# Turning the hidden values of an expert one step after their product instead of two

**Profiler page.** The page is one execution under the profiler, slowest core; times in us unless marked ns, Lnnn a source line. Parts: engine busy times, 40 slices in busy tenths (PEclk is TensorE's granted clock), DMA queues, the critical chain, the costliest instruction groups (busy, mean ns, idle before and its releaser), DMA issues.

```text
span 1452.2 us, 19666 instructions
## 1 busy us (share of the span) xinstructions
PE 1404.7 (97%) x7795; PEld 1158.6 (80%) x7795; DVE 1099.2 (76%) x1188; ACT 903.8 (62%) x997; POOL 52.2 (4%) x58
## 2 busy tenths in 40 slices
PE   7999999999999999999999999999999999999996
PEld 7989898999988999898776677677776777767774
DVE  7878655645446878665768898888988889888897
ACT  6746354544435756444557777777767678777885
POOL 0031000000000041000000000000000000000000
PEclk9999999999999999999899999999999999999999
DMA  8443452455555443444389999999999999999994
GB/s 320 147 144 117 146 174 92 169 185 192 175 189 192 147 142 116 154 174 166 118 320 404 384 365 400 392 386 387 355 406 392 382 391 354 408 396 379 385 387 165
DMA packets 54483, 388.41 MB, mean 267 GB/s; under 512 B 6000, under 2 KB 6256, under 8 KB 8176
## 3 DMA queue, kind: packets, MB, share of 16 engines
q1 hardware_dynamic: 53840, 384.98, 69.4%
q10 hardware_dynamic: 544, 2.10, 0.4%
HBM read 386.00 MB, written 1.05 MB: 267 GB/s over the span
## 4 chain that ended last, share of the span: by engine, by line
issue 52%; PE 44%; DVE 2%; DMA 1%; ACT 0%; POOL 0%; POOLq 0%; DVEq 0%; ACTq 0%
PE pb L1201 12%; PE pb L1203 12%; PE pb L1202 12%; PE pb L1349 1%; PE pb L1431 1%; PE pb L1451 1%; DMA arena<-in_mem 1%; PE pb L1182 1%; DVE xTl L1853 1%; DVE wlo L1804 0%; DMA h<-in_x 0%; PE pb L1441 0%; PE pb L1408 0%; PE pb L1407 0%; PE pb L1300 0%
## 5 line engine op out<-in xcount | busy, mean ns | idle before, releaser
L1883 DVE TENSOR_TENSOR wlo<-raw,whi 128x2048 fp32r<-128x2048 f32 x134 | 303.7, 2283 | 52.5 <-ACT whi L782 52.3
L1804 DVE TENSOR_TENSOR wlo<-raw,whi 128x2048 fp32r<-128x2048 f32 (+1 forms) x101 | 225.9, 2246 | 132.6 <-ACT whi L714 132.3
L782 ACT ACTIVATE whi<-raw 128x2048 fp32r<-128x2048 f32 x134 | 254.4, 1915 | 83.5 <-PE pb L1203 41.9
L714 ACT ACTIVATE whi<-raw 128x2048 fp32r<-128x2048 f32 (+1 forms) x101 | 190.0, 1884 | 172.0 <-PE pb L1203 163.3
L1201 PE MATMUL pb<-xTh,whi 128*128 128x256 f32 x736 | 210.2, 286 | 2.3 <-DVE xTl L1841 1.2
L1203 PE MATMUL pb<-xTh,wlo 128*128 128x256 f32 x736 | 208.2, 283 | 0.0
L1202 PE MATMUL pb<-xTl,whi 128*128 128x256 f32 x736 | 208.2, 283 | 0.0
L1883 DVE TENSOR_TENSOR kvXr<-kvX,whi 128x2048 fp32r<-128x2048 f32 x65 | 147.7, 2282 | 30.1 <-ACT whi L782 30.0
L782 ACT ACTIVATE whi<-kvX 128x2048 fp32r<-128x2048 f32 x65 | 123.7, 1914 | 45.9 <-PE pb L1203 21.7
L1657 PE MATMUL pb<-whi,xg 128*128 128x512 f32 x352 | 143.4, 407 | 1.3 <-DVE wlo L1883 0.7
L1201 PEld LDWEIGHTS pb<-xTh,whi 128*128 128x128 f32 x736 | 141.1, 192 | 4.2 <-issue 2.4
(11 more groups left out here) (410 smaller groups left out, 2816.7 us busy)
## 6 DMA issues: line engine op xcount, KB each, us to landing
raw<-in_ffn_w SPq DMA_DIRECT2D x184, 1024.0 KB, 7.3
kvX<-in_ffn_w SPq DMA_DIRECT2D x76, 1024.0 KB, 7.5
raw<-in_lin_w SPq DMA_DIRECT2D x64, 1024.0 KB, 4.9
arena<-in_ffn_w SPq DMA_DIRECT2D x37, 1024.0 KB, 7.5
raw<-in_lin_w SPq DMA_DIRECT2D x4, 536.0 KB, 5.4
arena<-in_mem ACTq DMA_DIRECT2D x2, 1024.0 KB, 8.6
h<-in_x SPq DMA_DIRECT2D x1, 1024.0 KB, 5.0
out<-xn SPq DMA_DIRECT2D x2, 512.0 KB, 3.1
```

What stands on the lines that cost most here:

```text
L714: nc.scalar.activation(whi[:, m % HRING, c], raw[:, m % RING, c], ACT.Copy).then_inc(hi_ready, 1)
L782: nc.scalar.activation(whi[:, split_no(p, n) % HRING, :], xraw_slots[slot], ACT.Copy).then_inc(hi_ready, 1)
L1804: V.tensor_tensor(wlo[:, m % RING, c], raw[:, m % RING, c], whi[:, m % HRING, c].bitcast(F32), ALU.subtract).then_inc(lo_ready, 1)
L1883: V.tensor_tensor(xlo_slots[slot], xraw_slots[slot], whi[:, split_no(p, n) % HRING, :].bitcast(F32), ALU.subtract).then_inc(lo_ready, 1)
```

**Old kernel.**

- median of 3 runs: 1454.23 us (1450.98 to 1454.89)
- profiled execution, its own time: 1454.23 us
- profiled execution, span: 1452.2 us
- TensorE (PE) busy: 1404.7 us, 97%
- VectorE (DVE) busy: 1099.2 us, 76%
- ScalarE (ACT) busy: 903.8 us, 62%
- bytes moved: 388.41 MB, mean 267 GB/s

**Task.**

```python
def swiglu(x, w1, w2):
    gate, up = jnp.split(x @ w1, 2, axis=-1)
    return (jax.nn.silu(gate) * up) @ w2          # 1024 -> 2 x 2816 -> 1024

def moe_ffn(x, router_w, w1, w2):                 # cut
    ...
    top_logit, top_idx = lax.top_k(logits, TOP_K)
    gates = jax.nn.softmax(top_logit, axis=-1)
    ...                                           # rows sorted by expert
    yb = lax.map(expert_group, (xb, blk_expert)).reshape(cap, d)
    yb = yb * slot_gate[:, None].astype(yb.dtype)
    return jnp.zeros_like(xt).at[slot_tok].add(yb)
```

**Change tried.** The turn of unit u - 2, the copy of its high part and the making of its low part are done for unit u - 1 instead, in the same places of the step, for both experts. Two waits of VectorE, which kept the gated product of unit u from overwriting the buffer of unit u - 2 before its turn, go. The buffers of the gated product stay two deep.

```diff
@@ ScalarE, the loop over steps
-                        if 2 <= u <= NF // 2 + 1:
-                            hidden_hi(i, u - 2)
+                        if 1 <= u <= NF // 2:
+                            hidden_hi(i, u - 1)
...
-                        if 2 <= u <= NF // 2 + 1:
-                            light_hidden_hi(i, u - 2)
+                        if 1 <= u <= NF // 2:
+                            light_hidden_hi(i, u - 1)
@@ TensorE, the loop over steps
                             second_product("H", i, u - NF // 2).then_inc(w_used, 1)
-                        if 2 <= u <= NF // 2 + 1:
-                            turn_hidden(i, u - 2)
+                        if 1 <= u <= NF // 2:
+                            turn_hidden(i, u - 1)
...
                             second_product("L", i, u - NF // 2).then_inc(w_used, 1)
-                        if 2 <= u <= NF // 2 + 1:
-                            turn_light(i, u - 2)
+                        if 1 <= u <= NF // 2:
+                            turn_light(i, u - 1)
@@ VectorE
                 def light_gated(i, j):
-                    if p or i or j >= 2:
-                        dve.wait_ge(lhid_turned, pair_no(p, i, j) - 2)
                     dve.wait_ge(lsilu_ready, pair_no(p, i, j))
...
                         if u < NF // 2:
-                            if p or i or u >= 2:
-                                dve.wait_ge(hid_turned, pair_no(p, i, u) - 2)
                             dve.wait_ge(silu_ready, full_no(p, i, u))
...
-                        if 2 <= u <= NF // 2 + 1:
-                            hidden_lo(i, u - 2)
+                        if 1 <= u <= NF // 2:
+                            hidden_lo(i, u - 1)
...
-                        if 2 <= u <= NF // 2 + 1:
-                            light_hidden_lo(i, u - 2)
+                        if 1 <= u <= NF // 2:
+                            light_hidden_lo(i, u - 1)
```

**Estimate beforehand.** The prediction took TensorE (671 of 690 us busy) and DMA (share 0.98) as both close to full in the expert stage; of 19 us of new waits about a quarter counts, 1454.2 + 5 = 1459 us, range 1450 to 1471.

**Outcome.** Run time went up by 1.6%.

With the change the kernel takes 1477.65 us (median of 4 runs, 1472.2 to 1478.58) beside 1454.56 us of the kernel before; the ratio is 1.0156, with a 95% interval of 1.0127 to 1.0186. It is slower, and the time lies above the predicted range of 1450 to 1471 us.

The account below looks back on a forecast made before the run.

Parts of the forecast that it names:

- the light turn would wait, and the heavy one not: Expert stage: the light turn needs the gated product VectorE makes in the same step; for the heavy, a light product lies between.
- the two waits of VectorE for turns: VectorE's waits for turns that the order has long met; removed by the change and counted as nothing.
- The size of the new waits: TensorE at light turns: half of the 44 wait about 0.85 us each, 22 x 0.85 = 19 us.
- The 0.85 us: TensorE's wait in the steps at 970.65 and 1004.67 us, where VectorE's gated product ends at 971.47 and 1005.52.
- the 8.5 us that the prediction named: TensorE's waits for a split on VectorE, placed by the prediction at the start of second products.
- only a quarter of the new waits would reach the end: Expert stage: of 19 us of new waits about a quarter, 5 us, lengthens the kernel, as transfers are queued ahead.
- A DMA share of 0.98: DMA engines in the expert stage, called close to full at once with TensorE, busy 671 of 690 us.
- new waits would replace waits for splits: TensorE: part of the new waits replaces waits for splits, one reason to let only 5 us reach the end.
- The prediction's way to a faster kernel: First steps of second products: split waits shorten by up to 8.5 us, DMA hides new waits, 1448 us; faster: 0.13.

**Why the prediction was right in direction and too small.**

The main cause of the slowdown: in 24 of the 44 light turns TensorE waits for the light expert's gated product, which VectorE makes, 34.2 us in all, since the turn now stands in the same step in which VectorE makes the product, instead of in the step behind it. That wait added alone to the kernel before, with all work in its old place, took 1472.71 us beside 1449.83 (ratio 1.0170); the change with the light turn half a step later, so that the product is ready, took 1447.95 us (ratio 0.9991).

Steps are named here by the unit of the heavy expert (H unit): 0 to 10 are its first products, 11 to 21 its second ones, and the light expert is three units behind.

Point by point:

- That the light turn would wait, and the heavy one not: right. The heavy half of the change alone took 1449.84 us beside 1450.14, the light half alone 1473.50. Between a heavy gated product and its turn lie a light product and the next heavy one. The light gated product is made in the very step of its turn, and there VectorE makes it behind a split of 2.29 us.
- That the two waits of VectorE for turns, which the change removes, are worth nothing: right. The heavy half alone drops one and the change with the later light turn drops both; neither differs from the kernel before.
- The size of the new waits, put at 22 turns of 0.85 us, 19 us: too small, and this step failed. There were 24 waits of 1.4 us in the mean (34.2 / 24). The 0.85 us was read from two steps in which both experts are in first products, and that is what such steps showed (0.80 to 0.86 us in H units 7 and 10). That the count came near is luck: only 8 of the 24 waits lie in steps of that kind. The four steps of each pair in which the heavy expert is in second products and the light one still in first products were not read, and there the waits were 2.0 (1.2 in the last pair), 1.1, 1.1 and 2.9 us. In these steps the heavy part is short on TensorE and VectorE is behind: in the kernel before TensorE already waited there for splits, 13.2 us at second products; the 8.5 us that the prediction named are the waits for one of three buffers, 0.9 us of them at first products.
- That only a quarter of the new waits would reach the end, as the transfers are nearly full: wrong, and this step failed most. The expert stage grew by 23.2 us with 34.2 us of waits, of which a quarter would be 8.6 us. A DMA share of 0.98 was taken for a bound. The queue's own waits show that transfers start when TensorE frees their slots. In the kernel before, over its whole span (queue, line, waited for: us, times, longest):

```profile
SPq L610 <- PE pb L1203: 335.4, 102, 24.9
SPq L610 <- PE pb L1658: 135.5, 88, 2.0
SPq L610 <- PE pb L1660: 82.5, 28, 3.1
```

  Of the first line 281.6 us lie between 740 and 1440 us. So a TensorE that is late makes the transfers late too: the DMA share fell from 0.98 to 0.96 and the rate from 385 to 373 GB/s. With TensorE given 16.7 us of needless transposes and no wait, 10.9 us reached the end, and the missing 5.8 us are the idle time at second products that the longer turns took up.
- That new waits would replace waits for splits: right, by 12.1 us (13.2 to 1.1 us ahead of second products), and another 2.9 us of light turns waiting for an earlier low part went too. 34.2 - 12.1 - 2.9 = 19.2 us is what is new on TensorE. The prediction's way to a faster kernel, a gain of up to 8.5 us from fewer waits for splits, thus came about only as a change of name: the same lateness of VectorE is met at the turn instead of at the product behind it.
- What the prediction didn't have: once in each of the four pairs TensorE's clock fell to half at one of the new waits. It is told below and comes to some 8 us. With the 19.2 us that makes 27, 4 us above the 23.2 measured; this rest isn't accounted for. Part of it may be TensorE's weight loads for light first products, which waited 5.7 us for splits before and 0.7 us after the change; how much of that reached the end no run shows.

The new edge also closes a loop. VectorE's split waits for ScalarE's, ScalarE's for TensorE to free a buffer, and TensorE in the turn for VectorE, which is behind the split. ScalarE's waits for TensorE rose from 63.0 to 94.3 us and VectorE's for ScalarE (`wlo`) from 51.7 to 68.9 us (740 to 1430 us before, 740 to 1449 us after). Putting the gated product ahead of the split to break it took 1487.85 us beside 1450.14: ScalarE then waited 110.8 us in the silu for VectorE, and its splits came late.

**What to carry to other kernels.**

When an in-order engine consumes a value earlier, look up where the producer makes it in every kind of step, the short ones at the change of phase first, and not in the steps that fill most of the stage. A DMA share near 1 is no reason to let waits of the engine that frees the buffers count for a quarter: ask what the queue waits for, and if it is that engine, count them whole, less the idle time that they replace (16.7 us of longer turns made 10.9 us here, with 5.8 us of idle time replaced). An in-order wait can be taken away by moving the consumer half a step (1447.95 us), while moving the producer ahead in its own queue put the wait on a third engine (1487.85 us).

**What the runs showed of the hardware.**

TensorE's clock fell at long waits, once in each pair. The kernel after, in the second pair behind the turn of H unit 11, then from the turn of H unit 14 on in the second, third and fourth pair (length, busy time by engine, PEclk, DMA share, GB/s):

```profile
1019.00:1021.00 2.00, 2.00 (x6) 1.54 (x6) 2.00 (x2) 0.69 (x2) 0.00 (x0) 0.50 0.99 418
...
1043.00:1046.00 3.00, 2.35 (x11) 1.94 (x12) 3.00 (x4) 0.32 (x2) 0.00 (x0) 1.00 0.89 344
...
1229.00:1231.00 2.00, 2.00 (x6) 1.57 (x5) 0.97 (x2) 0.00 (x0) 0.00 (x0) 0.50 0.98 406
...
1416.00:1418.00 2.00, 2.00 (x6) 1.56 (x5) 0.00 (x0) 0.00 (x0) 0.00 (x0) 0.53 0.56 238
```

In all four pairs TensorE had waited 2.9 us at the turn of H unit 14. In three of them (the first, third and fourth) the granted clock fell there to 0.50, half of full speed, 1.2 GHz instead of 2.4. In the second pair it stayed at 1.00 behind that wait; there it had fallen to 0.50 some 25 us earlier, behind the wait of 1.96 us at the turn of H unit 11, while waits of 1.99 and 1.98 us at that turn left it at 1.00 in the first and the third pair. The same heavy product takes nearly twice as long at half the clock. Its first matmul and the first of the light product behind it, third pair and second pair of the kernel after:

```profile
1228.02 0.79 PE L1201 MATMUL pb<-whi,xhTh 128*128 128x512 f32 x1
...
1233.31 0.52 PE L1689 MATMUL pb<-whi,xhL 128*128 128x512 f32 x1
```

```profile
1043.91 0.50 PE L1201 MATMUL pb<-whi,xhTh 128*128 128x512 f32 x1
...
1046.77 0.39 PE L1689 MATMUL pb<-whi,xhL 128*128 128x512 f32 x1
```

That is 5.29 us beside 2.86 for the same twelve matmuls, 2.4 us more; the first pair shows 5.28 us. In the second pair (H unit 12) and the fourth, where the clock was at half for a part of the product only, the twelve took 4.44 and 4.45 us, 1.6 us more. That is some 8 us beside the 23.2 that the stage grew. From the last waiting turn of a pair to the turn of H unit 5 of the next the kernel before takes 92.3 us each time; after the change it is 95.3, 92.6 and 95.3 us, the two long ones with the clock at half. The kernel before, whose longest wait in these steps is 1.5 us, shows 1.00 from 740 to 1440 us. The Trainium skill ("TensorE: Matmul & The Clock Gate", section "What's actually happening") says that the array's clock is gated by its recent activity and that "the default state is throttled, and activity releases the throttle"; the trace agrees, with 0.50 behind waits and, in the third pair, matmuls of 0.40 us again from 1233.67 us on, 6 us behind the turn. The same wait lowered the clock in one pair and not in another, so its cost isn't the same each time.
